# A two-layer hybrid decoder step on one Trainium2 core: the attention's output projection with column halves outermost

## The chip, the core and the metric

The kernel runs on one core of one Trainium2 chip. It is written against the engines directly: five instruction streams (PE is TensorE, ACT is ScalarE, DVE is VectorE, POOL is GpSimd, SP is SyncE, which here only starts DMAs) that wait for each other through semaphores named in the code. The metric is the device time of one execution in microseconds (us), lower is better; where several runs are made, their median counts.

## What is computed

512 prompt tokens and 8 x 8 sample tokens (576 rows, 1024 wide, all float32) pass through two layers. Layer 0 mixes by sliding-window attention, layer 1 by a diagonal state-space layer; after each mixer comes a mixture of 32 experts of which each token uses two. What matters for this change:

```python
def swa_prompt(xn, w_qkv, b_qkv, w_o, b_o, sinks):
    ...
    o = attend(qb, with_prev(kb), with_prev(vb), mask[:, None, None], sinks)
    y = o.reshape(bsz, seq, Q_DIM) @ w_o + b_o        # output projection, 1024 x 1024
...
def hier_moe(xn, w_rg, b_rg, w_re, b_re, w_gate, w_up, w_down):
    ...                                               # router, top 2 of 8 experts in the best of 4 groups
    g = jnp.einsum('td,edf->tef', t, w_gate)
    u = jnp.einsum('td,edf->tef', t, w_up)
    hid = jax.nn.silu(g) * u * combine[..., None].astype(g.dtype)
    out = jnp.einsum('tef,efd->td', hid, w_down)
...
    for layer in range(DEPTH):
        ...
        xp = xp + mp
        ...
        xp = xp + hier_moe(rmsnorm(xp, norm_ffn[layer]), *moe_w)
```

The state-space layer uses tables that depend on weights only. The kernel computes them during layer 0 and keeps them in DRAM (`blk_d`, eight blocks): the decayed inputs W, made on DVE by `w_block(k)`, and the rotation tables, made on POOL in two halves.

## The kernel before

The rows lie in five tiles t = 0 to 4: four of 128 tokens and one of 64. The program runs in phases; at the end of each, every engine but SP adds one to `phase_done` and waits for the other three. Phase 3 is the output projection, with the router's matmuls of layer 0; phase 4 is the mixture of experts of layer 0.

**Phase 3, PE.** After 32 transposes of the attention's output (L1778), the projection goes tile by tile: for tile t both column halves of 512 (16 matmuls of 128x512 each, L1796) into PSUM banks 4+5 or 6+7 by turns. Behind tile t's matmuls stand the transposes of tile t-1's normed rows (`xt_pe`, L785) and the router's matmuls of tile t-2 (`logits_pe`, L795). Tile 4 has 64 rows and packs its two halves side by side in the array.

**Phase 3, DVE.** First the column copy L1353 and `w_block`s (six 128x512 operations each, L1104 to L1109; W_0 to W_7). Their order is written out by hand: three ahead of tile 0, two ahead of tiles 1 and 2, one ahead of tile 3. For each tile DVE adds the bias (L1370) and both PSUM banks (L1372; for tile 4 L1376, twice 512 columns), ACT squares and takes the root (L747, L750), DVE takes the reciprocal (L770) and scales (L773): that is `norm_dve`, and its result `xn_done` is what `xt_pe` waits for.

**Phase 3, POOL.** Two halves of the rotation tables (L643 to L659) in one buffer; the second half waits until the first is stored in DRAM (`rot_out`).

**SP's queue.** SP issues in program order. Weights go into twelve slots of 1.5 MB: 0 to 3 in `RING`, 4 to 7 in `PH`, 8 to 10 in `XNT`, and one odd slot. Layer 0's experts take slots 3, 4, 5, 6, 7, 0, 1, 2, 10, 8, 9, 11 in that order (`ORDER0`) and then again. An expert's load is a gate and an up piece of 512 KB each (L476) and, one pair of experts later, the down piece (L487). Expert 3's slot 6 and expert 4's slot 7 hold the workspace of W (`WSB`) in phase 3, so ahead of expert 3 SP stores all eight W blocks (L462), the first table half between W_3 and W_4 and the second behind W_7 (`tables`, L444 and L446), and waits until all of it has landed. Slots 0 to 2 hold the projection's weights `w_o` (rows 0 to 383, 384 to 767, 768 to 1023) and are released together at the end of the projection. Experts 8 and 9 wait for `logits` and for the normed rows stored in DRAM (`xn_stored`). Expert 12 needs slot 3 again and waits for the first pair's `gate_up`.

**Phase 4.** `moe` routes on DVE (L1382 to L1459) while PE runs filler matmuls (`keep_busy`, L1594); then 16 pairs of experts: gather of 128 rows by POOL (L671), transposes (L1840), gate and up (`gate_up`, 32 instructions of L1852), down (L1873), scatter (L680). Each float32 matmul is two instructions in the trace.

## Time and profile before

| what | us |
|---|---|
| median of 3 runs | 933.92 |
| the three runs | 935.52, 925.84, 933.92 |
| span of the profiled execution, first to last instruction | 923.8 |
| projection: PE from 241.5 to | 309.7 |
| phase 4 starts | 322.1 |
| first pair's gate and up matmuls end | 357.6 |
| last pair's gate and up matmuls start | 462.3 |

Which of the three times belongs to the profiled execution is not told; a run is the span and what lies around it, and the nearest of the three, 925.84, stands 2.0 us above the span. All positions below are us from the span's start.

### The profile page before, as it was taken

How to read it: one execution, taken by the hardware profiler on the slowest of the kernel's cores; microseconds unless marked ns; L12 is line 12 of the kernel's file. 1: busy time of each engine (PE TensorE's matmuls, PEld its weight loads, DVE VectorE, ACT ScalarE, POOL GpSimd, SP SyncE). 2: the span in 40 equal slices, each digit the busy share in tenths (PEclk: the TensorE clock that was granted, in tenths of full speed). 3: DMA queues.
4: the chain of work that ended last, by engine and by line, in shares of the span. 5: the costliest groups of instructions: out<-in, count | busy, mean ns of one | idle time of the engine just before them, and what ended most of it. 6: DMA issues, size and time to landing. Idle time of an engine off the chain costs nothing.

```text
span 923.8 us, 12813 instructions
## 1 busy us (share of the span) xinstructions
PE 768.5 (83%) x4895; PEld 481.0 (52%) x4895; DVE 405.7 (44%) x1001; ACT 259.9 (28%) x554; POOL 151.3 (16%) x233
## 2 busy tenths in 40 slices
PE   3899977999899898999733689799999888999730
PEld 2344445868545695555423567544345487555410
DVE  3378695867588370111128677301112162211118
ACT  6020034635111202322213355310014311322113
POOL 1020003000779001332110201000000001333110
PEclk9999996979999889999976899899999979999885
DMA  9462135000532898999869787780131296999946
GB/s 341 145 201 101 51 112 221 2 0 2 200 117 114 290 411 303 409 411 402 351 201 309 198 209 174 212 313 0 49 133 46 70 396 245 405 409 408 396 156 226
DMA packets 75381, 201.81 MB, mean 218 GB/s; under 512 B 14872, under 2 KB 29592, under 8 KB 74264
## 3 DMA queue, kind: packets, MB, share of 16 engines
q1 hardware_dynamic: 58360, 161.77, 48.7%
q0 software_dynamic: 9696, 19.75, 6.1%
q10 hardware_dynamic: 7264, 19.46, 5.8%
q8 instruction: 40, 0.66, 0.3%
q14 instruction: 21, 0.17, 0.1%
HBM read 171.64 MB, written 39.39 MB: 228 GB/s over the span
## 4 chain that ended last, share of the span: by engine, by line
PE 63%; DMA 11%; DVE 11%; ACT 6%; SPq 5%; issue 3%; POOL 0%; PEldq 0%; DVEq 0%; POOLq 0%; PEld 0%; ACTq 0%
PE PSUM L2049 14%; PE PSUM L1852 10%; PE PSUM L1637 8%; PE PSUM L1796 7%; PE PSUM L1873 5%; DMA RING<-in_moe_w_up 3%; PE PSUM L1840 3%; DMA RING<-in_attn_w_qkv 3%; DVE X L1515 2%; SPq L476 2%; PE PSUM L1727 2%; PE PSUM L1999 2%; PE PSUM L1995 2%; DVE XNT L773 2%; PE PSUM L1594 2%
## 5 line engine op out<-in xcount | busy, mean ns | idle before, releaser
L1637 PE MATMUL PSUM<-RING,XNT 128*128 128x512 f32 (+2 forms) x256 | 94.5, 567 | 4.3 <-DMA RING<-in_attn_w_qkv 3.6
L1852 PE MATMUL PSUM<-PH 128*64 128x256 f32 x448 | 85.6, 399 | 8.4 <-DMA PH<-in_moe_w_up 3.9
L671 POOL DMA_INDIRECT PH<-xn_scratch,PH x32 | 32.5, 1017 | 342.4 <-DVEq L1459 247.7
L2049 PE MATMUL PSUM<-PH,XNT 128*128 128x512 f32 (+1 forms) x220 | 88.1, 593 | 0.3 <-PE PSUM L2049 0.3
L1852 PE MATMUL PSUM<-RING,PH 128*64 128x256 f32 x384 | 69.4, 392 | 11.2 <-DMA PH<-in_moe_w_up 6.4
L1594 PE MATMUL PSUM<-ONES,IDENT 128*128 128x128 f32 x348 | 49.8, 314 | 24.1 <-DVEq L1518 23.9
L1490 DVE TENSOR_TENSOR PH<-PH,PSUM 128x128 f32<-128x128 f32 x32 | 9.2, 289 | 136.3 <-ACT PH L976 136.3
L1637 PEld LDWEIGHTS PSUM<-RING,XNT 128*128 128x128 f32 (+1 forms) x256 | 40.4, 177 | 53.9 <-issue 47.7
L1852 PEld LDWEIGHTS PSUM<-PH 128*64 128x64 f32 x448 | 51.6, 144 | 27.0 <-issue 11.9
L1796 PE MATMUL PSUM<-RING,PH 128*128 128x512 f32 (+1 forms) x160 | 62.6, 593 | 0.0
L1594 PEld LDWEIGHTS PSUM<-ONES,IDENT 128*128 128x128 f32 x348 | 48.8, 229 | 24.5 <-DVEq L1518 24.0
L2049 PEld LDWEIGHTS PSUM<-PH,XNT 128*128 128x128 f32 (+1 forms) x220 | 36.3, 179 | 47.7 <-issue 47.6
L1576 DVE TENSOR_TENSOR PH<-PSUM,PH 128x512 f32<-128x512 f32 (+1 forms) x10 | 6.9, 690 | 116.3 <-ACT PH L1085 116.3
L1852 PEld LDWEIGHTS PSUM<-RING,PH 128*64 128x64 f32 x384 | 41.6, 142 | 30.9 <-issue 15.2
L747 ACT ACTIVATE XNT<-X 128x1024 f32<-128x1024 f32 (+1 forms) x25 | 26.4, 1054 | 103.1 <-DVE X L1372 52.5
L971 ACT ACTIVATE PH<-PSUM 128x1024 f32<-128x1024 f32 x32 | 32.8, 1025 | 67.8 <-PE PSUM L1840 67.8
L680 POOL DMA_INDIRECT y_scratch<-PH x32 | 32.0, 1000 | 95.9 <-DVE PH L1485 94.4
L2049 PE MATMUL PSUM<-RING,XNT 128*128 128x512 f32 (+1 forms) x100 | 43.4, 613 | 1.3 <-ACT XNT L1063 1.3
L1485 DVE COPY PH<-PSUM 128x512 f32<-128x512 f32 x32 | 22.2, 692 | 49.6 <-PE PSUM L1873 49.6
L1796 PEld LDWEIGHTS PSUM<-RING,PH 128*128 128x128 f32 (+1 forms) x160 | 26.3, 179 | 33.2 <-issue 33.2
L1873 PE MATMUL PSUM<-PH 128*64 128x512 f32 x112 | 42.3, 604 | 0.0
L976 ACT ACTIVATE PH<-PSUM 128x128 f32<-128x128 f32 x32 | 8.9, 278 | 114.6 <-PE PSUM L1852 114.6
(378 smaller groups left out, 1366.7 us busy)
## 6 DMA issues: line engine op xcount, KB each, us to landing
PH<-in_moe_w_gate SPq DMA_DIRECT2D x28, 512.0 KB, 10.9
PH<-in_moe_w_up SPq DMA_DIRECT2D x28, 512.0 KB, 13.2
RING<-in_moe_w_gate SPq DMA_DIRECT2D x24, 512.0 KB, 11.5
RING<-in_moe_w_up SPq DMA_DIRECT2D x24, 512.0 KB, 16.0
RING<-in_moe_w_down SPq DMA_DIRECT2D x24, 512.0 KB, 16.3
PH<-in_moe_w_down SPq DMA_DIRECT2D x24, 512.0 KB, 14.8
RING<-in_attn_w_qkv SPq DMA_DIRECT2D x4, 1536.0 KB, 18.3
XNT<-in_moe_w_gate SPq DMA_DIRECT2D x12, 512.0 KB, 16.6
```

What stands on the lines that cost most here:

```text
L671: pool.indirect_dma_start(out=XG[:, i % 2, :], out_offset=None, in_=xn_d[layer], in_offset=bass.IndirectOffsetOnAxis(ap=IDX[:, i:i + 1], a ...
L680: pool.indirect_dma_start(out=y_d[layer], out_offset=bass.IndirectOffsetOnAxis(ap=IDXS[:, i:i + 1], axis=0), in_=YB[:, i % 2, :], in_offse ...
L747: nc.scalar.activation(XN[0:r, t, :], X[0:r, t, :], ACT.Square, accum_out=SS[0:r, n, t:t + 1]).then_inc(S("squares"), 1)
L971: nc.scalar.activation(XGT[:, i % 2, :, :], bank(0, 2).rearrange("p b (c t) -> p (b c) t", c=4), ACT.Copy).then_inc(S("xgt_ready"), 1)
L1485: ve.tensor_copy(YB[:, b, 0:512], PSUM[:, 4 + 2 * b, :]).then_inc(S("yb_dve"), 1)
L1594: te.matmul(PSUM[:, b, 0:P], IDENT[:, :], ONES[:, :], start=True, stop=True)
L1637: last = te.matmul(PSUM[lo:hi, b0 + col // 512, col % 512:col % 512 + n], XT[:, c, t * P:t * P + r], RING[:, c // 2, (c % 2) * QKV + col:( ...
L1796: last = te.matmul(PSUM[p0:p0 + r, 4 + 2 * (t % 2) + n, :], OT[:, c, t * P:t * P + r], slot(SLOT[q])[:, (c % 3) * D + n * 512:(c % 3) * D ...
L1840: last = te.transpose(PSUM[:, c // 4, (c % 4) * P:(c % 4 + 1) * P], xg[:, c, :], IDENT[:, :])
L1852: last = te.matmul(PSUM[m * 64:(m + 1) * 64, 2 + i % 2, 0:2 * FF], XGT[:, i % 2, c, m * 64:(m + 1) * 64], gu[:, :, c, :], start=(c == 0), ...
L1873: last = te.matmul(PSUM[m * 64:(m + 1) * 64, 4 + 2 * b + n, :], HID[:, b, m, :], r, start=True, stop=True)
L2049: last = te.matmul(PSUM[p0:p0 + r, 2 * (i % 2) + w, :], XT[:, c, t * P:t * P + r], slot(SLOT[q])[:, (2 * (c % 3) + w) * 512:(2 * (c % 3) + ...
```

## The change

The projection's loop now has the column half n outermost and the tile t inside; step i = 5n + t writes one bank, 4 + i % 4. The weights lie accordingly: slot 0 holds rows 0 to 767 of columns 0 to 511, slot 1 the same rows of columns 512 to 1023, slot 2 the last 256 rows of both. Slot 0 is released after the first half, slots 1 and 2 after the second. DVE adds a half at a time: in the first half W blocks 0 to 7 in twos ahead of tiles 0 to 3, and for every tile the bias and the first 512 columns; it then waits for all five (`half_added`), and only in the second half comes `norm_dve`. Tile 4 packs two inputs' chunks instead of two halves, and DVE adds both partial sums. In SP's queue the eight W stores come first, then the first table half, then experts 3, 4 and 5 (5 in slot 0), and only ahead of expert 6 (slot 1) the second table half; the wait for all of `rot_out` moves behind layer 0's experts. The semaphores of the input rows and of the rows read back share names (`rows_in`), which moves nothing.

```diff
-            for j, k in enumerate([3, 3, 2]):
-                q = Q_WO + j
-                ring_load(q, [(slot(SLOT[q])[:, 0:k * D].rearrange("p (k n) -> p k n", k=k),
-                               w_o[0, 3 * j * P:(3 * j + k) * P, :].rearrange("(k p) n -> p k n", p=P))])
+            for n in range(2):
+                ring_load(Q_WO + n, [(slot(SLOT[Q_WO + n]).rearrange("p (k n) -> p k n", k=6),
+                                      w_o[0, 0:6 * P, n * 512:(n + 1) * 512].rearrange("(k p) n -> p k n", p=P))])
...
                             for k in range(NB):
-                                if k == 4:
-                                    tables(0)
                                 sp.wait_ge(S("w_ready"), k + 1)
...
-                            tables(1)
+                            tables(0)
                             for b in range(2):
                                 sp.wait_ge(S(f"vec_out{b}"), 16 * NB)
-                            sp.wait_ge(S("rot_out"), 32 * NB)
+                        if layer == 0 and e < RS + XS and SLOT[q] == 1:
+                            tables(1)
...
+            for n in range(2):
+                for t in range(NT):
+                    i = n * NT + t
+                    r = ROWS[t]
+                    if n == 0:
+                        for k in {0: (0, 1), 1: (2, 3), 2: (4, 5), 3: (6, 7), 4: ()}[t]:
+                            w_block(k)
+                        ch(ve.tensor_tensor(X[0:r, t, :], X[0:r, t, :], BO[0:r, :], ALU.add))
+                    dve.wait_ge(S("wo_done"), i + 1)
+                    xv = X[0:r, t, n * 512:(n + 1) * 512]
+                    ins = ve.tensor_tensor(xv, xv, PSUM[0:r, 4 + i % 4, :], ALU.add)
+                    if t == 4:
+                        ch(ins)
+                        ins = ve.tensor_tensor(xv, xv, PSUM[64:P, 4 + i % 4, :], ALU.add)
+                    ins.then_inc(S("x_updated" if n else "half_added"), 1)
+                    if n:
+                        norm_dve(dve, ch, 1, t)
+                if n == 0:
+                    dve.wait_ge(S("half_added"), NT)
...
+                    if t == 0:
+                        ring_wait(Q_WO + n)
+                        ring_wait(Q_WO + 2)
+                    if i >= 4:
+                        pe.wait_ge(S("half_added"), min(i - 3, NT))
+                    if i >= 4 + NT:
+                        pe.wait_ge(S("x_updated"), i - 3 - NT)
...
+                    if n and t == 1:
+                        pe.wait_ge(S("ot_ready"), 4)
+                    if n and t >= 1:
+                        xt_pe(pe, 1, t - 1)
+                    if n and t >= 2:
+                        logits_pe(pe, 0, t - 2)
+                pe.wait_ge(S("wo_done"), NT * (n + 1))
+                pe.sem_inc(S("ring_free"), 1 + n)
```

On PE, where tile 0's normed rows are transposed (`IDENT` is the identity for transposes, `XNT` the normed rows, `PH` the attention's output, `RING` the weights). Before:

```order
L1796 MATMUL PSUM<-RING,PH 128x512 [waits ot_ready]
L1796 MATMUL PSUM<-RING,PH 128x512 x15
L785 MATMUL PSUM<-IDENT,XNT 128x128 [waits xn_done,ot_ready]
L785 MATMUL PSUM<-IDENT,XNT 128x128 x7
L1796 MATMUL PSUM<-RING,PH 128x512 [waits x_updated,ot_ready]
L1796 MATMUL PSUM<-RING,PH 128x512 x15
```

The same place in the changed kernel, from the first half's last tile on:

```order
L1814 MATMUL PSUM<-RING,PH 64x512 [waits half_added,ots_ready]
L1814 MATMUL PSUM<-RING,PH 64x512 x7
L1809 MATMUL PSUM<-RING,PH 128x512 [waits wo_done,ring_full2,half_added,ring_full1,ot_ready]
L1809 MATMUL PSUM<-RING,PH 128x512 x7
L1809 MATMUL PSUM<-RING,PH 128x512 [waits half_added,ot_ready]
L1809 MATMUL PSUM<-RING,PH 128x512 x7
L787 MATMUL PSUM<-IDENT,XNT 128x128 [waits xn_done,ot_ready]
L787 MATMUL PSUM<-IDENT,XNT 128x128 x7
L1809 MATMUL PSUM<-RING,PH 128x512 [waits half_added,ot_ready]
```

The first transposes of normed rows stood behind two tiles; now seven half-steps stand ahead of them (five of the first half, two of the second), and three tiles' second halves are queued behind them.

On DVE, from the last operation of a W block to the first scaled tile. Before (behind W_2; L1104 begins W_3):

```order
L1109 TENSOR_TENSOR PH<-PH 128x512
L1370 TENSOR_TENSOR X<-X,PH 128x1024
L1372 TENSOR_TENSOR X<-X,PSUM 128x1024
L770 RECIPROCAL RSTD<-RSTD 128x1
L773 SCALAR_TENSOR_TENSOR XNT<-X,RSTD,GAM 128x1024
L1104 TENSOR_TENSOR PH<-PH,PSUM 128x512
```

In the changed kernel (behind W_7):

```order
L1111 TENSOR_TENSOR PH<-PH 128x512
L1373 TENSOR_TENSOR X<-X,PH 128x1024
L1376 TENSOR_TENSOR X<-X,PSUM 128x512
L1373 TENSOR_TENSOR X<-X,PH 64x1024
L1376 TENSOR_TENSOR X<-X,PSUM 64x512
L1379 TENSOR_TENSOR X<-X,PSUM 64x512
L1376 TENSOR_TENSOR X<-X,PSUM 128x512
L772 RECIPROCAL RSTD<-RSTD 128x1
L775 SCALAR_TENSOR_TENSOR XNT<-X,RSTD,GAM 128x1024
```

The first scaled tile stood behind three W blocks and one tile's additions; now it stands behind all eight W blocks and the first half's additions of all five tiles.

On SP's queue, around expert 3's load. Before:

```order
L446 DMA block_scratch<-PH 128x256
L476 DMA PH<-in_moe_w_gate 128x1024 [waits rot_out,vec_out1,vec_out0]
L476 DMA PH<-in_moe_w_up 128x1024
L487 DMA RING<-in_moe_w_down 128x1024 [waits ring_free]
L487 DMA PH<-in_moe_w_down 128x1024
L476 DMA PH<-in_moe_w_gate 128x1024
L476 DMA PH<-in_moe_w_up 128x1024
L476 DMA RING<-in_moe_w_gate 128x1024 [waits ring_free]
L476 DMA RING<-in_moe_w_up 128x1024
L487 DMA PH<-in_moe_w_down 128x1024 x2
L476 DMA RING<-in_moe_w_gate 128x1024 [waits ring_free]
```

In the changed kernel:

```order
L448 DMA block_scratch<-PH 128x256
L477 DMA PH<-in_moe_w_gate 128x1024 [waits vec_out1,vec_out0]
L477 DMA PH<-in_moe_w_up 128x1024
L488 DMA RING<-in_moe_w_down 128x1024 [waits ring_free]
L488 DMA PH<-in_moe_w_down 128x1024
L477 DMA PH<-in_moe_w_gate 128x1024
L477 DMA PH<-in_moe_w_up 128x1024
L477 DMA RING<-in_moe_w_gate 128x1024 [waits ring_free]
L477 DMA RING<-in_moe_w_up 128x1024
L488 DMA PH<-in_moe_w_down 128x1024 x2
L446 DMA block_scratch<-PH 128x2x256 [waits rot_ready]
```

Ten expert pieces that stood behind both table halves now stand between them; the wait for POOL's second half comes behind them.

## Rows read from the trace of the kernel before

**Rows 1.** The page: span, and busy time, share and instructions of each engine.

```profile
span 923.8 us, 12813 instructions
PE 768.5 (83%) x4895; PEld 481.0 (52%) x4895; DVE 405.7 (44%) x1001; ACT 259.9 (28%) x554; POOL 151.3 (16%) x233
```

**Rows 2.** The chain that ended last: start us, us, what (phases 3 and 4).

```profile
241.63 27.47 PE PSUM L1796 x64
...
302.69 7.04 PE PSUM L1796 x32
309.76 1.23 DVE X L1370
...
342.81 7.01 DMA PH<-xn_scratch,PH
...
352.26 5.36 PE PSUM L1852 x32
```

**Rows 3.** Stretches: length, busy us (instructions) by engine, TensorE clock, DMA share, GB/s.

```profile
320.00:330.00 10.00, 9.36 (x66) 9.04 (x67) 6.37 (x49) 1.75 (x4) 0.00 (x0) 0.74 1.03 417
...
356.00:358.00 2.00, 2.00 (x20) 1.25 (x17) 0.00 (x0) 0.28 (x1) 0.00 (x0) 1.00 0.00 0
...
440.00:450.00 10.00, 6.08 (x38) 4.22 (x37) 0.80 (x2) 0.88 (x2) 1.07 (x2) 0.83 1.03 407
```

**Rows 4.** SP's queue in order of time: start us, us, line, DMA, count.

```profile
310.60 0.33 SPq L476 DMA_DIRECT2D PH<-in_moe_w_gate  x1
...
336.51 4.34 SPq L487 DMA_DIRECT2D XNT<-in_moe_w_down  x2
357.67 0.33 SPq L476 DMA_DIRECT2D RING<-in_moe_w_gate  x1
```

**Rows 5.** DVE in order of time, phase 3; in brackets the idle time before.

```profile
243.55 0.69 DVE L1104 TENSOR_TENSOR PH<-PH,PSUM 128x512 f32<-128x512 f32 x1
...
252.16 0.69 DVE L1104 TENSOR_TENSOR PH<-PH,PSUM 128x512 f32<-128x512 f32 x1
...
256.36 1.25 DVE L1370 TENSOR_TENSOR X<-X,PH 128x1024 f32<-128x1024 f32 x1
257.64 1.22 DVE L1372 TENSOR_TENSOR X<-X,PSUM 128x1024 f32<-128x1024 f32 x1
...
261.89 1.32 DVE L773 SCALAR_TENSOR_TENSOR XNT<-X,RSTD,GAM 128x1024 f32<-128x1024 f32 x1
263.13 0.67 DVE L1104 TENSOR_TENSOR PH<-PH,PSUM 128x512 f32<-128x512 f32 x1
...
266.82 1.44 DVE L1109 TENSOR_TENSOR PH<-PH 128x512 f32<-128x512 f32 x1
268.41 0.69 DVE L1353 COPY PSUM<-PH 128x512 f32<-128x512 f32 x1
...
311.01 1.38 DVE L1376 TENSOR_TENSOR X<-X,PSUM 64x512 f32<-64x512 f32 x2
```

**Rows 6.** PE in order of time; in brackets the idle time before and its releaser.

```profile
236.14 5.50 PE L1778 MATMUL PSUM<-IDENT,XNT 128*128 128x128 f32 x32 [2.81 <-DVE PH L1329]
...
300.82 1.87 PE L795 MATMUL PSUM<-PH,XNT 128*128 128x36 f32 x16
...
314.86 3.50 PE L795 MATMUL PSUM<-PH,XNT 128*128 128x36 f32 x16 [2.42 <-ACT XNT L764]
...
349.96 1.13 PE L1840 MATMUL PSUM<-IDENT,PH 128*128 128x128 f32 x8 [1.18 <-DMA PH<-xn_scratch,PH]
```

**Rows 7.** POOL in order of time, phase 3: second table half, first and last operation.

```profile
277.67 0.13 POOL L643 MEMSET PH<- 128x16 f32 x1 [6.15 <-DMA block_scratch<-PH]
...
300.48 2.13 POOL L659 TENSOR_TENSOR PH<-PH 128x512 f32<-128x512 f32 x1
```

**Rows 8.** PE in order of time, the same steps of layer 1.

```profile
772.23 1.04 PE L1840 MATMUL PSUM<-IDENT,PH 128*128 128x128 f32 x8
774.44 3.67 PE L1852 MATMUL PSUM<-RING,PH 128*64 128x256 f32 x32 [1.17 <-ACT PH L971]
```

More of the change, by code:

```diff
@@ L532, in _ @@
             rows_back(0)
+            sp.wait_ge(S("rot_out"), 32 * NB)
             for k in (0, 1):
@@ L742, in norm_act @@
             if n == 0:
-                act.wait_ge(S(f"x_in{t}"), 16)
+                act.wait_ge(S(f"rows_in{t}"), 16)
             else:
@@ L1511, in moe @@
                     r = ROWS[t]
-                    dve.wait_ge(S(f"yg_full{t}"), 16 * (layer + 1))
+                    dve.wait_ge(S(f"rows_in{t}"), 16 * (layer + 2))
                     for k in range(2):
@@ L1780, in _ @@
                 last.then_inc(S("o_transposed"), 1)
-            for t in range(NT):
-                r = ROWS[t]
-                if t < 4:
-                    pe.wait_ge(S("ot_ready"), t + 1)
-                else:
-                    pe.wait_ge(S("ots_ready"), 2)
-                if t >= 2:
-                    pe.wait_ge(S("x_updated"), t - 1)
-                for pair in ([[0], [1]] if t < 4 else [[0, 1]]):
-                    for c in range(KC):
-                        q = Q_WO + c // 3
-                        if t == 0 and pair[0] == 0 and c % 3 == 0:
-                            ring_wait(q)
-                        for n in pair:
-                            p0 = 64 * n if t == 4 else 0
-                            last = te.matmul(PSUM[p0:p0 + r, 4 + 2 * (t % 2) + n, :], OT[:, c, t * P:t * P + r],
-                                             slot(SLOT[q])[:, (c % 3) * D + n * 512:(c % 3) * D + (n + 1) * 512],
-                                             start=(c == 0), stop=(c == KC - 1))
-                last.then_inc(S("wo_done"), 1)
-                if t == 1:
-                    pe.wait_ge(S("ot_ready"), 4)
-                if t >= 1:
-                    xt_pe(pe, 1, t - 1)
-                if t >= 2:
-                    logits_pe(pe, 0, t - 2)
@@ L1807, in _, with wo_weights @@
-            pe.wait_ge(S("wo_done"), NT)
-            pe.sem_inc(S("ring_free"), 3)
+            def wo_weights(n, c):
+                if c < 6:
+                    return slot(SLOT[Q_WO + n])[:, c * 512:(c + 1) * 512]
+                return slot(SLOT[Q_WO + 2])[:, n * 1024 + (c - 6) * 512:n * 1024 + (c - 5) * 512]
+            for n in range(2):
+                for t in range(NT):
+                    i = n * NT + t
+                    r = ROWS[t]
+                    if t < 4:
+                        pe.wait_ge(S("ot_ready"), t + 1)
+                    else:
+                        pe.wait_ge(S("ots_ready"), 2)
+                    if t == 0:
[5 more added lines that the diff above has]
+                        pe.wait_ge(S("x_updated"), i - 3 - NT)
+                    if t < 4:
+                        for c in range(KC):
+                            last = te.matmul(PSUM[0:r, 4 + i % 4, :], OT[:, c, t * P:t * P + r], wo_weights(n, c),
+                                             start=(c == 0), stop=(c == KC - 1))
+                    else:
+                        for c in range(0, KC, 2):
+                            for h in range(2):
+                                last = te.matmul(PSUM[64 * h:64 * h + 64, 4 + i % 4, :], OT[:, c + h, t * P:t * P + r],
+                                                 wo_weights(n, c + h), start=(c == 0), stop=(c == KC - 2))
+                    last.then_inc(S("wo_done"), 1)
+                    if n and t == 1:
[6 more added lines that the diff above has]
+                pe.sem_inc(S("ring_free"), 1 + n)
```

26 lines of the change are left out of this document (7 added, 19 removed).

## The prediction, made before the changed kernel was run

> **What bounds the kernel now.** I read the page first: PE is busy for 83% of 923.8 us [rows 1], so what counts is where PE waits and who holds it. The chain of waits, cut to phases 3 and 4, gives three stretches [rows 2]. From 241.6 to 309.7 it is PE alone: 160 projection instructions, with the transposes and router matmuls between them, no wait. Then comes a tail over DVE, ACT and routing to the first gather at 342.8, which takes 7.0 us to land, and the first pair's gate and up matmuls from 352.3 to 357.6. After that one has to look at the DMA share, not at PE: in 440 to 450 the DMA engines are full at 407 GB/s while PE works 6.1 us of 10 [rows 3]. So the experts' stage is bound by loading.
>
> The question for this change is therefore whether loads that start earlier shorten that stage. SP's queue answers it [rows 4]: expert 3's load is held until 310.6; SP's last issue before its next stop begins at 336.5, and then it stands until 357.7, for expert 12 needs the slot that the first pair frees. In 356 to 358 the DMA engines move nothing, at a share of 0.00 [rows 3]. All loads that can be made before the first pair's gate and up matmuls end are done by then. The stage's length is counted from that end (357.6), and an earlier load fills the same slots earlier and buys a longer pause. **What decides the time is when the first pair's gate and up matmuls end**, and that hangs on the projection's end and the routing.
>
> **Part 1, the loads.** Between the two table halves SP now issues ten pieces of 512 KB (three experts' gate and up pieces, four down pieces). At 407 GB/s a piece of 0.524 MB takes 1.29 us, the ten 12.9 us [rows 3]. They leave the time after the projection and go to a stretch where the queues were nearly empty. By the argument above this is worth nothing on the path, as long as the other 18 pieces land before the first pair is ready. That is checked in part 4. The new layout of `w_o` moves the same bytes some 100 us ahead of their use: nothing.
>
> **Part 2, PE waits for DVE in the middle (the main term).** PE's own work: four tiles' halves take 27.47 us (64 instructions), tile 4's half 3.52 us (half of 7.04) [rows 2]. From 241.5: first half done at 272.5, second halves of tiles 0 and 1 at 286.2. Next in PE's queue are the transposes of tile 0's normed rows. Behind them stand the second halves of tiles 2 to 4, so PE can't pass.
>
> When are those rows ready? DVE's list from 243.55 on. A W block costs 4.30 us when it stands alone: two from 243.55 to 252.16 [rows 5]. W_3, beside POOL's large operations, took 5.28 us (263.13 to 268.41), since the operations with both inputs in SBUF are stretched: 1.44 us (L1109) where others take 0.7 [rows 5]. POOL's first half ends at about 271.5, and now waits until SP has stored all eight W blocks, so W_5 to W_7 meet no POOL work. I take W_2 at 4.5, W_3 5.2, W_4 5.1, and the rest at 4.25. Each tile adds 1.28 us for the bias and about 0.7 for 512 columns, together 2.0 (L1370, and L1376 at 1.38 for two [rows 5]); tile 4 has two sums, 2.7; the second column copy costs 0.7. So: 252.16 + 2.0 + 4.5 + 5.2 + 2.0 + 0.7 + 5.1 + 4.25 + 2.0 + 4.25 + 4.25 + 2.0 + 2.7 = 291.1. Then tile 0's second half, 0.7: 291.8. From the end of the addition to the end of the scaling it took 4.35 us before (258.86 to 263.21, with ACT's table load in it) [rows 5]: **rows ready at 296.1, PE stalls 9.9 us**. Before, the same wait cost nothing, since tile 1's 16 matmuls stood beside three W blocks. The `half_added` waits ahead of it cost nothing (PE takes tile 1's bank again at 272.5, DVE has emptied it at 265.9; tile 2's at 279.4 against 277.9), and if that were late it would only take from the stall behind it, whose end DVE sets. Behind the stall PE needs about 10 us per tile and DVE with ACT 4, so PE goes on without further stalls.
>
> **Part 3, the clock after the stall.** After an idle 2.81 us the 32 transposes took 5.50 us; eight transposes of this size take 1.04 from the first start to the last end [rows 8], a little less where more follow, so about 3.5 were due: +2.0. After 2.42 us idle the router matmuls took 3.50 for 1.87: +1.6 [rows 6]. A stall of 9.9 us is longer than any of these; I take **+2.0 us**, from the longer of the two, and as bounds 0 and 4, twice as much, for the clock was at 0.74 in the mean of 320 to 330 still, though PE had worked nearly without pause since 314.9 [rows 3]. The page TensorE: Matmul & The Clock Gate of the Trainium skill warns of this change's pattern in its section Loop structure matters more than you think: a wait inside the loop that leaves PE idle for 8 us sends it back to half clock, while waits that other matmuls cover cost nothing. The rows agree on the fact; that page gives no price for it here, so the sum stands by the rows alone.
>
> **Part 4, the tail, POOL and the fill.** Behind the last projection matmul DVE no longer adds the bias first: 1.25 us less, **-1.2**. Then PE idles about 1.2 instead of 2.42 us ahead of the next router matmuls, and these may keep full clock: up to -1.6 more, which I leave out of the sum and keep as a bound.
>
> POOL's second table half starts when the first is stored: W_7 at 286.4, then the 6.15 us that POOL waited for the same before [rows 7] and 0.3 for the last W store, so 292.8; it runs 24.9 us (277.67 to 302.61) [rows 7], to 317.7. PE left the phase at 322.1 and now does at 322.1 + 9.9 + 2.0 - 1.2 = 332.8, so POOL has 15 us to spare, and DVE's wait for `rot_out`, which stands in the middle of the routing, has more.
>
> SP stands at POOL's second half until 317.7 and has stored it by 322; then two experts' gate and up and two down pieces (6 x 1.29 = 7.7 us), then from 332.8 the other 12 pieces, 15.5 us, to 348.5. The first pair needs its slot turned over only after about 365: covered by 16 us.
>
> The DMA engines are thus nearly idle when the first gather runs (now near 351). Before, it landed after 7.0 us among full queues [rows 2], PE idled 1.18 us for it behind its filler [rows 6], and the gate and up matmuls took 5.36 us [rows 2]. In layer 1, the transposes followed the filler without a wait (no idle stands in brackets) and the same 32 instructions took 3.67 [rows 8]. I take the same here: **-1.1 and -1.7**, with 0 as the other end.
>
> **The sum**: +9.9 + 2.0 - 1.2 - 1.1 - 1.7 = **+7.9 us**, all of it before the experts' stage, which then takes as long as before. The profiled execution's span would be 923.8 + 7.9 = 931.7, and with the 2.0 us around it 933.7. Against the median shown, 933.92, the forecast is **941.8 us**, +0.85%. The three runs spread over 9.7 us, which I read as spread of the runs and not of the kernel; about 1% is what a measurement can tell from no change.
>
> **Rivals.**
>
> A. POOL holds DVE for longer than that in the first half: slower, 941.8 + 4.8 = 946.6. If each operation of W_2 to W_4 with both inputs in SBUF and each bias addition meets a whole POOL operation (L659 took up to 2.13 [rows 7]), a W block costs some 1.6 us more than I took, three blocks 4.8, and PE's stall grows by the same. From 1.5 us on it takes the time beyond 1%. For: W_3's stretched operations [rows 5]. Against: in the mean they lost 0.5 us each, not 1 to 2. The page SBUF — State Buffer of the Trainium skill (section SBUF: two separate sides) says that a DVE operation with two SBUF inputs and a GpSimd operation that reads SBUF exclude each other for the whole instruction; by that rule the larger price holds. The trace shows 1.44 us where a full wait would give 1.7 to 2.7.
>
> B. The stall is nearly paid back: not slower, 0 to +4 us, 934 to 938. Mechanism: W_2 to W_4 run clean because POOL's work falls elsewhere (-2.3), the clock is back at once (-2.0), and the tail keeps full clock (-1.6): together +2.0. It needs most of them at once. For: layer 1's faster steps [rows 8]. Against: PE's half clock behind each of two shorter waits [rows 6].
>
> C. The earlier loads do shorten the experts' stage: faster, by up to the 12.9 us less the 7.9, so -5, 929. It decides if the slots are not full at 357.7, for instance if some execution loads slower. Against it stands the DMA share of 0.00 in 356 to 358 [rows 3].
>
> D. The late second table half holds the phase or the routing. It starts 15 us later than before and has 15 us to spare; price 0 up to that point and one for one behind it. At 5 us beyond, it would be 947.
>
> **How the numbers follow.** Forecast case (+4 to +12) 0.55; A, with the clock's bound, 0.18; B 0.15; C 0.07; D 0.05. Slower by over 1% means over +9.3 us: 0.4 of the forecast case (0.22), all of A, half of D: 0.42. Faster by over 1% needs -9.3, which only C with a favourable spread of the runs reaches: 0.05. Within 1%: 0.53. The terms alone give +3 to +15 for 8 in 10 (937 to 949); the runs before lay up to 8 us below their median, and a median of three can fall there, so the range reaches to 930 below and to 952 above, where A and the clock's upper bound (+2) come together with the same spread.
>
> **What would show it.** In the profile of the changed kernel: PE waits some 10 us for DVE's scaling (L775) ahead of the first transposes L787, behind 112 instructions of the projection, and the clock is at half for some us behind it; projection ends near 321, phase 3 near 333; expert 3's load is issued near 291 and not at 311; SP waits for POOL until near 318; the DMA engines idle for more than 10 us twice, between 305 and 318 and ahead of the first pair's end; the first gather lands in 4 to 6 us; from the first pair's end to the last pair's start the stage lasts 104.7 us as before. I am wrong if PE's wait is below 6 or above 14 us, if the experts' stage itself changes by over 3 us, or if the phase waits for POOL.

## The result, and the profile after

Timed over 20 runs each, the changed kernel takes **935.23 us** (928.18 to 942.64) and the kernel before 929.04 us (924.60 to 935.52). The ratio is 1.0056, with a 95% interval of 1.0033 to 1.0078: slower by 5.2 us, between 3.1 and 7.2. (The ratio leaves out executions over 1.5% above the fastest of their kernel, one of the changed kernel's, and is not the quotient of the two medians, 1.0067.) The time lies in the predicted range (930 to 952) and the loss is below 1%. The number itself missed: the forecast of 941.8 stands 12.8 us above what the kernel before takes by these runs, and the difference of the medians is 6.2.

The page first: PE's busy time hardly moved, the span did (before: [rows 1]).

```profile
span 931.8 us, 12832 instructions
PE 771.1 (83%) x4895; PEld 480.9 (52%) x4895; DVE 405.4 (44%) x1007; ACT 260.1 (28%) x554; POOL 148.6 (16%) x233
```

PE in order of time, phase 3 to the first pair of experts (before: [rows 6] and the chain [rows 2]); in brackets the idle time before and its releaser:

```profile
243.15 27.63 PE L1809 MATMUL PSUM<-RING,PH 128*128 128x512 f32 x64
...
274.78 13.97 PE L1809 MATMUL PSUM<-RING,PH 128*128 128x512 f32 x32 [0.42 <-PE PSUM L1814]
296.96 1.94 PE L787 MATMUL PSUM<-IDENT,XNT 128*128 128x128 f32 x8 [8.21 <-DVE XNT L775]
...
319.90 3.65 PE L1814 MATMUL PSUM<-RING,PH 128*64 128x512 f32 x16
...
327.48 1.98 PE L797 MATMUL PSUM<-PH,XNT 128*128 128x36 f32 x16 [1.19 <-ACT XNT L766]
...
348.34 2.41 PE L1841 MATMUL PSUM<-PH 128*128 128x25 f32 x20 [1.36 <-DVE PH L1455]
350.60 7.23 PE L1600 MATMUL PSUM<-ONES,IDENT 128*128 128x128 f32 x48
357.67 1.05 PE L1856 MATMUL PSUM<-IDENT,PH 128*128 128x128 f32 x8
```

The stall is the third row. PE had finished 112 projection instructions at 288.75 (274.78 + 13.97) and stood 8.21 us for the scaling of tile 0's rows. What DVE did until those rows were ready, in order of time: the last operation of W_7, the additions of tiles 3 and 4, tile 0's second half, and the scaling (before: [rows 5]).

```profile
286.39 0.69 DVE L1111 TENSOR_TENSOR PH<-PH 128x512 f32<-128x512 f32 x1
287.23 1.23 DVE L1373 TENSOR_TENSOR X<-X,PH 128x1024 f32<-128x1024 f32 x1
...
291.78 0.69 DVE L1376 TENSOR_TENSOR X<-X,PSUM 128x512 f32<-128x512 f32 x1
...
295.49 1.33 DVE L775 SCALAR_TENSOR_TENSOR XNT<-X,RSTD,GAM 128x1024 f32<-128x1024 f32 x1
```

The chain of waits has the steps behind it: start us, us, what. The two rows of L1809 are the halves of tiles 2 and 3, the same 16 instructions.

```profile
296.96 1.94 PE PSUM L787 x8
298.90 8.96 PE PSUM L1809 x16
...
310.45 6.95 PE PSUM L1809 x16
...
359.89 3.67 PE PSUM L1868 x32
```

Stretches of the changed kernel (columns as in [rows 3]; the clock is the third number from the end) say why tile 2's half took 8.96 us and tile 3's 6.95: the granted clock was at half in 298 to 302, 0.88 in the mean of 302 to 306, and full later.

```profile
298.00:302.00 4.00, 4.00 (x9) 2.05 (x8) 1.45 (x2) 1.91 (x4) 3.53 (x10) 0.50 1.02 408
302.00:306.00 4.00, 4.00 (x10) 1.70 (x9) 0.00 (x0) 0.00 (x0) 3.61 (x9) 0.88 1.01 404
310.00:318.00 8.00, 8.00 (x28) 4.13 (x28) 2.18 (x3) 1.01 (x2) 6.13 (x5) 1.00 0.25 95
```

SP's queue and POOL's second table half moved as the prediction said (before: [rows 4, 7]). Expert 3's load is issued at 292.50, then SP stands from 298.26 to 316.45 for POOL, and the table's second half, from 294.67 to 316.4, holds nobody.

```profile
292.50 0.49 SPq L477 DMA_DIRECT2D PH<-in_moe_w_gate  x1
...
297.13 1.13 SPq L488 DMA_DIRECT2D PH<-in_moe_w_down  x2
316.45 0.38 SPq L446 DMA_DIRECT2D block_scratch<-PH  x1
...
363.61 0.33 SPq L477 DMA_DIRECT2D RING<-in_moe_w_gate  x1
```

```profile
294.67 0.12 POOL L645 MEMSET PH<- 128x16 f32 x1 [20.92 <-DMA block_scratch<-PH]
...
315.10 1.27 POOL L661 TENSOR_TENSOR PH<-PH 128x512 f32<-128x512 f32 x1
```

Put together, where the two profiled executions differ (us, from the positions of PE's rows):

| stretch | before | after | difference | forecast |
|---|---|---|---|---|
| start of the projection | 241.47 | 243.15 | +1.7 | 0 |
| projection | 68.24 | 80.40 | +12.2 | +11.9 |
| its end to phase 4 | 12.41 | 9.26 | -3.2 | -1.2 |
| phase 4 to the first gate and up matmul | 30.14 | 27.08 | -3.1 | -1.1 |
| the first pair's gate and up matmuls | 5.37 | 3.68 | -1.7 | -1.7 |
| experts' stage to the last pair's start | 104.65 | 103.62 | -1.0 | 0 |
| from there to layer 1's L2065 (before: L2049) | 139.13 | 141.95 | +2.8 | 0 |
| span | 923.8 | 931.8 | +8.0 | +7.9 |

The last row agrees with the forecast by coincidence, and that is worth seeing. Between the start of the projection and the end of the first pair's matmuls, where the forecast has all its terms, the difference is +12.2 - 3.2 - 3.1 - 1.7 = **+4.3 us**, which agrees with the timed +5.2 (3.1 to 7.2). The rest of the +8.0 lies ahead of the projection and in the later stages, whose work on PE did not change, and the experiments show how much these vary by themselves.

### The profile page after: what moved, and what is told of

Read it like the earlier page. It is cut to its first block, busy times and chain, and to the rows that moved or that the text cites. A ratio compares the mean times of both kernels' runs of the same rounds, so it can differ in the third digit from the quotient of the medians.

```text
span 931.8 us, 12832 instructions
## 1 busy us (share of the span) xinstructions
PE 771.1 (83%) x4895; PEld 480.9 (52%) x4895; DVE 405.4 (44%) x1007; ACT 260.1 (28%) x554; POOL 148.6 (16%) x233
## 4 chain that ended last, share of the span: by engine, by line
PE 61%; DVE 14%; DMA 11%; ACT 6%; SPq 3%; issue 2%; PEldq 0%; POOL 0%; DVEq 0%; PEld 0%; POOLq 0%; ACTq 0%
PE PSUM L2065 14%; PE PSUM L1868 11%; PE PSUM L1643 8%; PE PSUM L1889 5%; DMA RING<-in_moe_w_up 3%; PE PSUM L1856 3%; PE PSUM L1600 3%; DMA RING<-in_attn_w_qkv 3%; DVE X L1521 2%; PE PSUM L1733 2%; PE PSUM L2015 2%; PE PSUM L2011 2%; PE PSUM L1809 2%; DVE XNT L775 2%; DMA PH<-PH 1%
## 5 line engine op out<-in xcount | busy, mean ns | idle before, releaser
L1868 PE MATMUL PSUM<-PH 128*64 128x256 f32 x448 | 83.7, 394 | 9.2 <-DMA PH<-in_moe_w_up 5.7
L2065 PE MATMUL PSUM<-PH,XNT 128*128 128x512 f32 (+1 forms) x220 | 88.2, 594 | 0.3 <-PE PSUM L2065 0.3
L2065 PEld LDWEIGHTS PSUM<-PH,XNT 128*128 128x128 f32 (+1 forms) x220 | 36.6, 181 | 48.0 <-issue 48.0
L1809 PE MATMUL PSUM<-RING,PH 128*128 128x512 f32 x128 | 57.9, 612 | 0.4 <-PE PSUM L1814 0.4
L2065 PE MATMUL PSUM<-RING,XNT 128*128 128x512 f32 (+1 forms) x100 | 43.4, 613 | 1.3 <-ACT XNT L1065 1.3
L1809 PEld LDWEIGHTS PSUM<-RING,PH 128*128 128x128 f32 x128 | 24.9, 197 | 31.3 <-issue 31.3
```

The lines of the kernel that those rows point to most:

```text
L1809: last = te.matmul(PSUM[0:r, 4 + i % 4, :], OT[:, c, t * P:t * P + r], wo_weights(n, c), start=(c == 0), stop=(c == KC - 1))
L1868: last = te.matmul(PSUM[m * 64:(m + 1) * 64, 2 + i % 2, 0:2 * FF], XGT[:, i % 2, c, m * 64:(m + 1) * 64], gu[:, :, c, :], start=(c == 0), ...
L2065: last = te.matmul(PSUM[p0:p0 + r, 2 * (i % 2) + w, :], XT[:, c, t * P:t * P + r], slot(SLOT[q])[:, (2 * (c % 3) + w) * 512:(2 * (c % 3) + ...
```

## The experiments

Two theories stood at the start. **Mine:** what counts is when the first pair's gate and up matmuls end; PE's stall and the clock behind it cost, the earlier loads buy only an idle queue for the first gather. **The rivals:** the earlier loads shorten the experts' stage (C), or the table half's new place costs by itself (D). In the diffs below "after" and "before" is the kernel that is edited. Every ratio is to the kernel before, timed on the same chip.

### The two kernels again

Both without an edit.

> The kernel before once more, for a second profile. Theory: projection to last pair 219 to 223 us; the state-space layer's stretch moves by several us by itself and can be as long as the changed kernel's. Rival: the stretch is 139 to 140 again, so that the changed kernel's 142 and more is the change's doing.

> The changed kernel once more, for a second profile and more times. Theory (what the change does lies between the projection's start and the last pair; ahead of it and behind it the two kernels run the same instructions): the stretch from the projection's first matmul to the last pair's gate and up matmuls is 221 to 227 us again (224.0 in the first profile, 220.8 in the kernel before), while the start of the projection and the state-space layer's stretch move by several us from run to run in either kernel. Total +3 to +7 us against the kernel before. Rival (the change also slows the state-space layer, 139.1 before and 142.0 in the changed kernel's first profile): that stretch is at or above 142 here and at 139 to 140 in a second profile of the kernel before.

Before again: 929.86 us (8 runs), ratio 0.9997 (0.9953 to 1.0040). After again: 933.75 us (12 runs), 1.0036 (1.0002 to 1.0070). The loss is there again, the stall too: 8.22 us ahead of the same transposes. From the projection's start to the last pair's start the changed kernel's two profiles take 224.0 and 223.9 us, those of the kernel before 220.8 and 219.8: here the loss, 3 to 4 us, stands clear of what the profiles vary. The second profile of the kernel before is the more useful one. Its span is 932.8 us, 9.0 above the first one's, for the same instructions. Up to the last pair's start the two differ by only 1.0; but from there to layer 1's L2049 one took 139.1 and the other 146.3. PE's waits in that stretch, 480 to 612 (us in total, times, longest), say what it was. The kernel before, first profile:

```profile
PE PSUM L1995 <- DMA PH<-PH: 5.0, 3, 3.1
```

The same kernel, second profile:

```profile
PE PSUM L1995 <- DMA PH<-PH: 12.0, 3, 7.0
```

So 7 us of this span are three waits for DMAs, far behind the change. Over the other profiles that stretch takes 142 to 148 us, whatever the edit (145.6 in the changed kernel's second), so the +2.8 of the table need not be the change's doing. A difference of two profiled spans says nothing below some 9 us here; stretches do.

### The loads back behind both table halves

After, with all table stores and their wait ahead of expert 3's load, as the kernel before has it; loops and DVE's order stay as changed.

```diff
                             tables(0)
+                            tables(1)
                             for b in range(2):
                                 sp.wait_ge(S(f"vec_out{b}"), 16 * NB)
-                        if layer == 0 and e < RS + XS and SLOT[q] == 1:
-                            tables(1)
+                            sp.wait_ge(S("rot_out"), 32 * NB)
```

> The changed kernel with one thing put back: both table halves are stored and have landed ahead of expert 3's load, as in the kernel before, so that no expert piece goes out between them. Theory (earlier loads do not shorten the experts' stage, they only empty the queues for the first gather): in the changed kernel the second half was stored by 321; the 28 pieces then start near 323 and take 36 us, to about 360, just ahead of the first pair's end at 363.6. The stage from that end stays at 104 us; the first gather runs among full queues and costs 1 to 3 us (gather wait 1.2, gate and up matmuls at half clock 1.7). Against the changed kernel 0 to +3 us, against the kernel before +5 to +8 us. Rival (the earlier loads pay in full): the ten pieces' 12.9 us come back, against the changed kernel +10 to +13 us.

938.46 us (10 runs), ratio 1.0091 (1.0059 to 1.0124). The loads start at 321.75 instead of 292.50, and the experts' stage takes 103.58 us against 103.62: rival C falls, for some 29 us of earlier loading change the stage by nothing. What the late loads cost is elsewhere, in the chain of waits of this kernel:

```profile
349.98 7.75 DMA PH<-xn_scratch,PH
357.86 1.96 PE PSUM L1855 x8
...
360.98 5.35 PE PSUM L1867 x32
```

The first gather takes 7.75 us among full queues and PE idles 2.94 for it; in the changed kernel it lands under PE's filler (issued at 352.56, its transposes at 357.67, no idle time in brackets). From 358 to 366 the clock here was 0.60, in the changed kernel at 360 to 363 it was 1.00:

```profile
358.00:366.00 8.00, 6.83 (x40) 4.33 (x40) 0.00 (x0) 2.31 (x2) 0.99 (x1) 0.60 0.92 364
```

So the 5.35 against 3.67 us of the same 32 instructions is clock, lost behind the wait for the gather. Routing is 4.0 us longer and the matmuls 1.7: the earlier loads are worth up to 5.7 us in the profile and, by the two ratios, some 3.3 us when timed (the two intervals overlap, so the size is not certain). The prediction gave them 2.8.

### SP's new order alone

Before, with only the diff's two edits to SP's order around expert 3 and its moved wait for `rot_out`.

```diff
-                                if k == 4:
-                                    tables(0)
...
-                            tables(1)
+                            tables(0)
...
-                            sp.wait_ge(S("rot_out"), 32 * NB)
+                        if layer == 0 and e < RS + XS and SLOT[q] == 1:
+                            tables(1)
```

> The kernel before with the changed order in SP's queue alone (W stores, first table half, experts 3 to 5, second table half; the wait for all tables behind the experts); projection, W order and slots are as before. Theory (POOL's second half is late and, without PE's stall as cover, holds phase 3): W_7 ends at 299.5, POOL starts its second half near 306 and ends near 331 against a phase end of 322.1: phase 4 starts 8 to 9 us late, total +6 to +9 us. Rival (POOL is off the path, earlier loads empty the queues for the gather): 0 to -3 us.

935.18 us (12 runs), ratio 1.0054 (1.0021 to 1.0087). PE in order of time, at the start of phase 4, and POOL's last table operation:

```profile
325.21 6.78 PE L1594 MATMUL PSUM<-ONES,IDENT 128*128 128x128 f32 x40 [4.67 <-POOLq L324]
```

```profile
303.60 0.13 POOL L643 MEMSET PH<- 128x16 f32 x1 [33.71 <-DMA block_scratch<-PH]
...
323.41 1.26 POOL L659 TENSOR_TENSOR PH<-PH 128x512 f32<-128x512 f32 x1
```

Without PE's stall the phase ends at 320.5 for PE, but POOL, which may start its second half only when W_7 and the first half are stored, ends at 324.7: the whole phase waits 4.67 us. Mechanism D is real. In the changed kernel it costs nothing, since W_7 is done early there, at 287.1: POOL's half runs from 294.67 to 316.4, and PE reaches phase 4 at 332.8. Even without the 11.7 us of stall and lost clock PE would come at some 321 (an estimate from these rows), later than POOL. What makes the stall, eight W blocks in the first half, is also what lets POOL end in time. The stretch from the projection's start to the last pair's start is 225.1 us against 220.8 and 219.8, which agrees with the timed +5.0 (expected were +6 to +9).

### The stall taken away

After, with the W blocks spread over both halves, so that tile 0's normed rows stand behind five blocks instead of eight, and the first table half's stores back between W_3 and W_4.

```diff
-                        for k in {0: (0, 1), 1: (2, 3), 2: (4, 5), 3: (6, 7), 4: ()}[t]:
-                            w_block(k)
+                    for k in {0: (0,), 1: (1, 2), 2: (3,), 3: (4,), 6: (5,), 7: (6,), 8: (7,)}.get(i, ()):
+                        w_block(k)
```

> The changed kernel with its halves, but W blocks 0 to 4 in the first half (1, 2, 1, 1 ahead of tiles 0 to 3) and 5 to 7 ahead of tiles 1 to 3 of the second half, and the first table half stored between W_3 and W_4 again, so that POOL starts early. Theory (PE's stall is DVE's eight W blocks in the first half): the wait of 8.2 us ahead of the first transposes of normed rows falls below 1 us and the half clock behind it goes too; PE works through, phase 4 starts 3 us earlier than in the kernel before (shorter tail), expert 3 is loaded from about 307. Total against the kernel before -2 to -6 us, against the changed kernel -7 to -11 us. Rival (the halves themselves cost, by the packing of tile 4, by the serial chain of addition, norm and transposes per half tile of 7 us, or by the layout of the projection's weights): the stall moves behind each tile of the second half and the time stays within 2 us of the changed kernel.

931.72 us (12 runs), ratio 1.0021 (0.9990 to 1.0053). In PE's timeline the wait is gone and the projection takes 69.04 us instead of 80.40 (68.24 in the kernel before, so the halves themselves cost at most 0.8):

```profile
290.76 1.04 PE L788 MATMUL PSUM<-IDENT,XNT 128*128 128x128 f32 x8
```

That is 11.4 us less, and by the two ratios only some 3.3 of them are gained, with intervals that overlap (expected was a time 2 to 6 us below the kernel before). The chain of waits tells where 8.6 went, 5.9 in the routing and 2.7 in the first pair's matmuls:

```profile
331.41 7.29 DMA block_scratch<-PH
...
338.80 1.49 DVE PH L1452
...
346.67 7.77 DMA PH<-xn_scratch,PH
...
356.89 6.39 PE PSUM L1869 x32
```

W_7 now comes late, at 311.0, so the ten expert pieces are issued from 313.76 on, and the second table half's stores only behind them:

```profile
318.70 1.83 SPq L489 DMA_DIRECT2D PH<-in_moe_w_down  x2
320.58 0.59 SPq L446 DMA_DIRECT2D block_scratch<-PH  x1
...
331.41 0.87 SPq L448 DMA_DIRECT2D block_scratch<-PH  x1
```

They took until 332.28 to issue and 7.29 us to land, and DVE's wait for `rot_out` in the middle of the routing, to which the prediction gave more than 15 us to spare, held the routing until 338.8: 32.93 us against 27.08. The gather among full queues and the matmuls at the low clock behind it are back too.

### Both table halves first, the stall away

The kernel just shown, with the second half's stores right behind W_7, ahead of expert 3.

```diff
-                        if layer == 0 and e < RS + XS and SLOT[q] == 1:
-                            tables(1)
+                            tables(1)
                             for b in range(2):
```

> The changed kernel with the W blocks spread over both halves as in e4_w_spread, but both table halves stored ahead of expert 3 (the first between W_3 and W_4, the second behind W_7). In e4_w_spread PE's wait was gone, but DVE waited in the routing until 338.7 for the second table half, which SP had issued behind ten expert pieces from 320.6 to 332.3. Theory (that wait is why e4_w_spread gained so little): the chain holds no table store in the routing; from phase 4's start to the first pair's matmuls 29 to 31 us instead of 32.9, projection to last pair 217 to 220 us against 221.8 in e4_w_spread and 224 in the changed kernel; total -1 to -3 us against the kernel before. Rival (the first gather among full queues is what holds the routing): 32 to 33 us stay, total 0 to +2 us.

929.53 us (12 runs), ratio 0.9978 (0.9941 to 1.0015). The second half's stores no longer hold the routing; what holds it is the first gather among full queues, as in the kernel before:

```profile
351.70 1.55 PE L1856 MATMUL PSUM<-IDENT,PH 128*128 128x128 f32 x8 [2.63 <-DMA PH<-xn_scratch,PH]
```

Routing is back at 30.37 us, the stretch from the projection's start to the last pair's start is 219.8 us, as in the kernel before (220.8 and 219.8). Against the changed kernel's 1.0056 (1.0033 to 1.0078) the intervals stand apart. So with halves outermost the kernel costs no more than before, as far as 12 runs can tell, once DVE's list and the stores are arranged for it; the loss was the order, not the loop.

### Matmuls over the wait, to keep the clock

After, with 32 filler matmuls ahead of the first transposes; the stall stays.

```diff
+                    if n and t == 1:
+                        keep_busy(32, 0)
                     if n and t >= 1:
                         xt_pe(pe, 1, t - 1)
```

> The changed kernel with 32 filler matmuls of 128 columns on PE in the place of its wait ahead of the first transposes of normed rows (they compute nothing that is used). Theory (the wait costs its own length and, on top, 3.1 us of half clock behind it: transposes 1.94 for 0.9, tile 2's half 8.96 for 6.9): PE stays at full clock behind the wait, total 2 to 3.5 us less than the changed kernel, +2 to +3 us against the kernel before. Rival (the half clock behind the wait is made good later, in the slack of the tail): no change against the changed kernel.

PE in order of time:

```profile
284.87 7.31 PE L1600 MATMUL PSUM<-ONES,IDENT 128*128 128x128 f32 x64
293.12 1.09 PE L787 MATMUL PSUM<-IDENT,XNT 128*128 128x128 f32 x8 [0.95 <-DVE XNT L775]
294.05 7.03 PE L1809 MATMUL PSUM<-RING,PH 128*128 128x512 f32 x16
```

The transposes take 1.09 us and not 1.94, the tile's half 7.03 and not 9.16: with the idle time nearly gone the clock stays, and the projection takes 77.35 us instead of 80.40. That the clock's share is 3.05 us is shown in the profile. In the time it isn't: 935.19 us (12 runs), ratio 1.0055 (1.0026 to 1.0085), equal to the changed kernel's 1.0056, with intervals that leave room for a gain of 3 us or none. Inconclusive for the time.

### The bias addition alone

Before, with the bias addition ahead of the wait for the projection's tile.

```diff
-                dve.wait_ge(S("wo_done"), t + 1)
                 b0 = 4 + 2 * (t % 2)
                 ch(ve.tensor_tensor(X[0:r, t, :], X[0:r, t, :], BO[0:r, :], ALU.add))
+                dve.wait_ge(S("wo_done"), t + 1)
```

> The kernel before with the bias added ahead of DVE's wait for the projection's tile instead of behind it (same work). Theory (1.25 us of the changed kernel's shorter tail is the bias, and the shorter idle time of PE keeps its clock): the tail from the last projection matmul to phase 4 falls from 12.4 to between 9.3 and 11.2 us, as in the changed kernel (9.26). The load of the experts still ends near 354, so of what the first pair gains up to 3.3 us come through. Total -1 to -3 us. Rival (the tail's gain is lost in the routing, whose clock and gather vary): 0.

PE in order of time, the router matmuls of the tail:

```profile
316.52 2.06 PE L795 MATMUL PSUM<-PH,XNT 128*128 128x36 f32 x16 [1.25 <-ACT XNT L764]
```

The tail takes 9.80 us instead of 12.41: 1.2 for the addition and 3.50 - 2.06 = 1.4 for the router matmuls behind a wait of 1.25 instead of 2.42. That is 2.6 of the 3.2 us by which the changed kernel's tail is shorter, without its loop. Timed: 927.88 us (12 runs), ratio 0.9999 (0.9967 to 1.0030); a gain of 2.6 us (0.9972) lies inside the interval, neither shown nor excluded.

### The best of it

Before, with the bias first, the W blocks as 3, 3 and 2 instead of 3, 2, 2, 1, and the second table half only ahead of expert 5.

```diff
-                            tables(1)
...
+                        if layer == 0 and e < RS + XS and SLOT[q] == 0:
+                            tables(1)
...
-                for k in {0: (0, 1, 2), 1: (3, 4), 2: (5, 6), 3: (7,), 4: ()}[t]:
+                for k in {0: (0, 1, 2), 1: (3, 4, 5), 2: (6, 7), 3: (), 4: ()}[t]:
```

> The kernel before, tile by tile, with three edits: the bias ahead of the wait; W blocks 3, 3, 2 ahead of tiles 0, 1, 2; and in SP's queue experts 3 and 4 ahead of the second table half, which stands ahead of expert 5, the first half staying between W_3 and W_4. Theory (what is good in the changed kernel is the shorter tail and the empty queues at the first gather; what is bad is PE's wait): W_7 is stored near 291 instead of 300, expert 3 goes out near 292, six pieces before the projection ends, the slots are full near 345 instead of 354, PE does not wait in the projection. Tail 9.3 to 11.2, projection to last pair 214 to 219 us against 220.8; total -3 to -7 us. Rival (the routing is bound otherwise, or DVE's tighter list makes PE wait at the transposes of tile 1): total 0 to -2 us.

925.46 us (12 runs), ratio 0.9965 (0.9925 to 1.0004). Expert 3's load goes out at 295.06 instead of 310.60, PE waits 0.94 us for the longer list, and the tail takes 9.30. From the projection's start to the last pair's start it is 218.3 us. The chain still has a gather of 7 us and matmuls at the low clock behind it:

```profile
338.70 7.00 DMA PH<-xn_scratch,PH
...
348.17 6.35 PE PSUM L1853 x32
```

Ten more filler matmuls in layer 0 should cover that wait:

```diff
-                keep_busy(24, 7)
+                keep_busy(24 if layer else 34, 7)
```

> e6_best with ten more filler matmuls on PE (34 for 24) between the token lists and the first pair's transposes in layer 0. In e6_best PE idled some 3 us there for the gather and the first gate and up matmuls took 6.35 us at half clock; in the changed kernel they took 3.67. Theory (each us of the first pair's matmuls counts, since the experts' stage is counted from their end): they take 3.7 to 4.5 us, projection to last pair 215 to 217 us against 218.3, total -4 to -8 us against the kernel before. Rival (the filler only delays the transposes, or the stage's end is set by something else than the first pair's end): no change against e6_best.

They do in the chain (the 68 instructions are the new filler), and the first pair's matmuls take 3.68 us:

```profile
341.75 10.14 PE PSUM L1595 x68
...
353.96 3.68 PE PSUM L1853 x32
```

925.53 us (12 runs), ratio 0.9965 (0.9932 to 0.9998), no other than without them. In the profile 3.0 us of filler replace 1.96 us of waiting and save 2.7 us of matmuls; but this execution lost 1.9 us of clock in the tail (11.16 for 9.30) and 0.7 in L1826 besides, so that the stretch to the last pair's start is 218.7 us, none the shorter. What the filler is worth alone, some 1.7 us as an estimate, is less than 12 runs can show. These two are the fastest versions seen, by some 3.3 us against the kernel before; the first one's interval holds 1, the second one's ends just below it (0.9998).

## Why the prediction was right and wrong

**The step that failed is the base.** "Against the median shown, 933.92, the forecast is 941.8 us." The median of those three runs stood 4.9 us above what 20 runs give, 929.04, and 34 others have their median at 928.66. The prediction took the spread of 9.7 us as a reason to widen the range and not as a reason to doubt the median; the span of the profiled execution lay nearest to the lowest of the three, which was told and not used. With the base at 929.04 the same sum would have given 936.9, 1.7 us above the 935.23 measured. What stayed right is the range, which reached down to 930 because the runs' spread was allowed for, and the chances: within 1% had the largest.

**The stall** (+9.9) was the right term: 8.2 us, 8.6 with a wait at L1809 ahead of it. DVE's list came out well: rows ready 54.6 us behind the start of the projection by the working, 53.7 in the trace (296.82 less 243.15). PE reached its place at 45.6 instead of 44.7. Between them, and with 0.42 us that PE waited ahead of L1809 for its own last matmuls of the first half (a wait that the prediction does not have), the term was 1.3 us too large.

**The clock** (+2.0, bounds 0 and 4) was 3.1: 1.1 in the eight transposes and 2.0 in the tile behind them. The 3.05 us that the filler gave back in the projection are the same number from the other side. The nearest row had an idle time of 2.8 us; with 8.2 the bound was nearer than the row. The Trainium skill's page TensorE: Matmul & The Clock Gate (section Loop structure matters more than you think) has a wait of 8 us inside the loop send the engine back to half clock; the trace agrees, with 0.50 in 298 to 302 behind 8.21 us.

**The tail** (-1.2) was -3.2. The missing 1.6 was named in the prediction ("which I leave out of the sum and keep as a bound") and came: the router matmuls took 1.98 us behind a wait of 1.19. **Routing** (-1.1) was -3.1, in both profiles of the changed kernel (27.1 us against 30.1 and 30.0). The term was too small because it took the gather's wait from one profile, 1.18 us. In the second profile of the kernel before, L1825 took 2.41 us and not 3.34, and the routing was no shorter: PE then waited longer for the gather, and the transposes behind it went at half clock.

```profile
350.42 1.94 PE L1840 MATMUL PSUM<-IDENT,PH 128*128 128x128 f32 x8 [3.51 <-DMA PH<-xn_scratch,PH]
```

So what set the routing's length before was when the gather landed, and the earlier loads take that away: with them put back it was 31.1 us. Both misses have one thing in common: PE's short waits were costed by their length, when the clock behind a wait can cost as much again. **Gate and up** (-1.7) was -1.7, and what stands behind it, which the prediction took from a comparison with layer 1 and did not name, is the clock: 0.57 in 352 to 356 of the kernel before, 1.00 in 360 to 363 of the changed one.

**The sum** to the first pair's end is thus +4.3 instead of +7.9.

**The experts' stage** as bound by loading from a full set of slots: right, 103.5 to 104.7 us in all ten profiles of experiments and the two of the result. Rival C (0.07) is refuted by the late loads. **Rival D** (0.05) didn't occur in the changed kernel. It does when W_7 comes late: under the old order of the W blocks it holds the phase, with the blocks spread it holds the routing, through the stores.

**Rival A** didn't occur: W_2 to W_4 took 14.2 us from start to start, where the prediction had 14.8 and the rival 4.8 more. DVE's operations with both inputs in SBUF took up to 1.12 us instead of 0.69 beside POOL's work, the bias addition once 1.52 instead of 1.23: in order of time,

```profile
264.84 1.52 DVE L1373 TENSOR_TENSOR X<-X,PH 128x1024 f32<-128x1024 f32 x1
...
269.04 1.12 DVE L1108 TENSOR_TENSOR PH<-PH 128x512 f32<-128x512 f32 x1
```

and POOL beside them:

```profile
265.35 1.91 POOL L656 TENSOR_TENSOR PH<-PH 128x512 f32<-128x512 f32 x1
...
268.34 1.26 POOL L658 TENSOR_TENSOR PH<-PH 128x512 f32<-128x512 f32 x1
```

When L1108 starts at 269.04, POOL's L658 has 0.56 us to go; L1108 takes 0.43 more than its 0.69, that is the rest of POOL's operation less 0.13 to 0.14. All eight stretched TENSOR_TENSOR operations with both inputs in SBUF in phase 3 of the changed kernel, and all twelve in the kernel before, come out by that sum within 0.01 us. It holds the other way too: L656 starts at 265.35 beside the bias addition, which ends at 266.36, and takes 1.91 us where 1.04 is its least (1.01 + 1.04 - 0.14). The page SBUF — State Buffer (section SBUF: two separate sides) of the Trainium skill says that whichever of the two starts first holds the shared ports for its whole instruction while the other is blocked; the trace agrees. What the prediction had wrong, in its reading of 1.44 us and in the rival's price, is that this costs a whole POOL operation each time. It costs what is left of one, and that is why the working with 0.5 us held.

**Rival B** (nearly paid back) was half right: the tail's full clock came, the clean W blocks and the clock at once did not.

What stays open: why the filler ahead of the transposes and the bias addition, each 2.6 to 3 us in a profile, are not seen in medians of 12 runs. Intervals 5 to 6 us wide can hide them; whether they are instead lost further on was not settled.

## What to carry to other kernels

When work is moved ahead of a point for which another engine waits, sum the list of the engine that carries it up to that point, against the other's work: that sum was right within 1 us here. Then ask what else hangs on the end of that list before you reorder it, because a cure for the wait moves it too (here the spread W blocks made W_7 late, and with it the loads and the table stores behind them). And put the base on as many runs as the effect needs: three runs that spread by 1% can't carry a forecast of 1%.

## What the hardware showed that was not expected

A short wait can cost more in clock than in time, and not always. Behind 1.24 us of idle time the same 16 router matmuls took 3.43 us in one kernel (the best with filler) and 1.98 in another (without it); the first one's granted clock in 315.8 to 319.2 was 0.54:

```profile
315.80:319.20 3.40, 3.39 (x17) 3.32 (x17) 0.56 (x1) 0.00 (x0) 0.00 (x0) 0.54 0.96 328
```

The first gather of 128 rows took 7.0 to 7.8 us from issue to landing in the kernels whose chain shows it, while the experts' loads kept the DMA engines full (a share of 0.95 in 337 to 346 of the best kernel without the extra filler). It took at most 5.1 us in the changed kernel, where it was issued at 352.56, as the last of them landed. And a kernel on one core, with the same instructions, ran between 919.8 and 941.4 us over 33 executions (one of 23 others took 988.9); two profiles of it differ by 9.0 us, 7.0 of which lie in three waits for DMAs.

DVE and POOL held each other up by exactly what was left of the other's operation, as the section above shows. So a DVE operation with both inputs in SBUF is best costed by the rest of the POOL operation that it meets, here 0.2 to 1.1 us.
